# An eight-core encoder layer: the SWA logits and the halo's ranking move into the top-k search, the output projection is summed mixer by mixer, and the weights get three more slots

## The chip, the cores and the metric

The kernel runs on all 8 cores of one Trainium2 chip. Each core computes 128 of the 1024 tokens. The time is the device time of the slowest core, in microseconds (us); lower is better.

## The reference, cut to what matters

One layer: a token-mixing sub-layer with four mixers side by side (gMLP, sparse attention with a top-k of 256 keys, pooling, sliding-window attention), then a gated feed-forward stage with a causal convolution. Everything is float32, with D = 1024 and D_FF = 2816.

```python
h = rms_norm(x, norm1_g) * (1 + sc1) + sh1            # sh, sc, g: six parts of silu(c) @ w_ada + b_ada
za, zq, zk, zv, zqi, zki, zwi, zc, zdq, zdk, zdv = split(h @ w_in)
# A, gMLP: u * (W_s LN(v) + b) over blocks of 128 positions
u, v = split(gelu(za)); ya = u * (masked_ws @ layer_norm(v) + bs)
# B, DSA: index scores choose 256 keys for each query
score = sum_h wi[h] * relu(qi[h] . ki) ; idx = top_k(score, 256)
logits = q . k[idx] / 8 + rel_bias ; yb = softmax(logits) @ v[idx]
# C, pooling: trailing means over 2, 4, 8, 16 positions minus identity, times a small matrix
yc = (pooled @ pool_w) * pool_scale
# D, SWA: a band of 128 keys, with one learned sink a head
e = exp(dq . dk / 8 + bias - m) ; yd = (e / (e.sum() + exp(sink - m))) @ dv
y = rms_each_mixer([ya, yb, yc, yd]) * mix_out_g ; x = x + g1 * (y @ w_out)
h = rms_norm(x, norm2_g) * (1 + sc2) + sh2
a, gate = split(h @ w_up) ; x = x + g2 * ((gelu(causal_conv3(a) + cb) * gate) @ w_down)
out = rms_norm(x, final_g)
```

## The kernel before, in words

**Tokens.** A core holds its own 128 tokens as the last rows of the sequence and two tokens ahead of them, the halo, since the convolution of the feed-forward stage reads them. Tensors of own tokens and halo are 130 columns wide. The halo has its own small copy of each mixer; its 896 possible keys are 14 blocks of 64 (`HB`), and its 2 x 4 heads stand in a few rows of one tile.

**Weights.** All weights come in units of 128 x 1024 float32 (512 KB) in the order of the list `RING`, issued by the sync queue; a unit may be loaded once the one before it in its slot is used (`unit_used`). The ring has 6 slots; 4 more are free once the split input tiles are done with, and the feed-forward stage uses all 10 (`FFN_SLOTS`). The modulation weights w_ada go through 5 side slots. GpSimd multiplies such a unit with the spread condition (`ada_product`, L543), ScalarE sums it (`ada_sum`, L715) and then issues the load of the next unit into the same slot (L662).

**Instruction order.** Every engine runs one list that is written out by hand; a wait holds all that stands behind it on that engine. The stages that bear on the change are these.

- *Index scores and search.* VectorE finds each query's 256th score bit by bit: `search(high, ...)` over the upper 16 bits, `search(low_half, ...)` over the lower 16, each step one pass over 1024 scores with a count (`verdicts`, L1100) and two short operations. Then it counts equal scores and writes the choice into `score` (last operation L1159).
- *Keys and values.* Meanwhile TensorE computes them from parts split in two: `norm_high` on ScalarE makes `h_hi`, `norm_low` on GpSimd makes `h_lo` (L554), one for each of 8 tiles.
- *Ranking of the halo's keys.* Each of the 14 blocks' own scores is compared with all 896 (`compare` and `count` on ScalarE, L773 and L779). VectorE adds the ties and the block itself behind the search (L1168 to L1178) and writes what is chosen into `rank_t`.
- *Projections and logits* on TensorE (L1457, L1465): q, the DSA logits of four heads, dq, dk, dv, SWA logits, c, halo logits, and the gMLP input.
- *Masks.* `mask(hd)` (L1163 to L1165) bars the keys that weren't chosen in one head and takes the maximum; ScalarE's exponential, TensorE's transposes (`turn`) and products with the values (`values`) follow.
- *Mixer outputs.* Rows `y` are squared and summed by ScalarE, scaled by VectorE (`norm_mixers`), transposed by TensorE and copied as features `y_t` (`features_out`, L901). The output projection multiplies each of 8 units with 8 tiles of `y_t` (`project`).
- *Feed-forward stage.* Its first up-projection is the first row of L1781 on `h`; pairs of tiles are then computed in turn.

## Time and profile before

| | before |
|---|---|
| two runs | 382.5 and 390.79 us, median 386.65 |
| the profiled execution | 383.24 us, with a span of 381.4 us on its slowest core |
| busy share of the span: TensorE, its weight loads | 78%, 66% |
| VectorE, ScalarE, GpSimd | 74%, 62%, 49% |
| mean granted TensorE clock of the two dies | 0.925 and 0.931 |
| moved by DMA | 84.26 MB, 221 GB/s over the span |

The span runs from the first to the last instruction of the slowest core. The shares are averages over stages of different kinds. The page cuts the span into 40 slices of 9.5 us; TensorE is busy less than half of a slice at the start, between 153 and 172 us, and between 191 and 200 us. Between 153 and 172 us VectorE is busy over 90%. The DMA engines move nothing between 162 and 181 us, and are busy 90% or more in most slices of the feed-forward stage.

### The profile page before, as it was taken

Reading aid. Unit: us, or ns where it says so; the run is one execution under the profiler, and the core shown is the slowest. Engines: PE = TensorE matmul, PEld = TensorE weight load, DVE = VectorE, ACT = ScalarE, POOL = GpSimd, SP = SyncE. Lnnn points to the kernel's source line nnn. Section 1 sums busy time; section 2 is a strip of 40 time slices with the busy share of each in tenths; the row PEclk is TensorE's granted clock in tenths of the full one; section 3 lists DMA queues with packets and bytes.
Section 4 is the critical chain, followed back from the end, with each engine's and each line's share of the span. In section 5 each row is a group of like instructions: output and inputs, shape, how many; then the busy total and the mean of one; then the engine's idle time right before and its main releaser. Section 6 shows DMA issues by size and latency. Waiting matters only on the chain.

```text
span 381.4 us, 5226 instructions; the slowest of 8 cores (377.9 to 381.4 us)
## 1 busy us (share of the span) xinstructions
PE 299.4 (78%) x1858; PEld 251.8 (66%) x1858; DVE 281.4 (74%) x451; ACT 236.9 (62%) x428; POOL 186.7 (49%) x117
## 2 busy tenths in 40 slices
PE   3447997878999786018849979776998899999992
PEld 1043654457998576005849969765987798988981
DVE  0768845999999999996965551476788777777774
ACT  3667895748878774006555876265776675665563
POOL 2045857998988097002999341916238122222200
PEclk9999998999899989557969977999999899999997
DMA  8999999973003989400755568868896999999501
GB/s 217 316 349 335 309 325 240 254 250 106 1 2 105 259 310 281 150 0 0 242 179 185 162 226 274 280 192 263 300 310 247 332 317 330 296 314 308 210 2 56
DMA packets 26860, 84.26 MB, mean 221 GB/s; under 512 B 3993, under 2 KB 6689, under 8 KB 26834
## 3 DMA queue, kind: packets, MB, share of 16 engines
q1 hardware_dynamic: 22400, 69.48, 57.0%
q10 hardware_dynamic: 4434, 14.45, 12.2%
q8 instruction: 15, 0.25, 0.3%
q14 instruction: 11, 0.09, 0.1%
HBM read 83.35 MB, written 0.56 MB: 220 GB/s over the span
## 4 chain that ended last, share of the span: by engine, by line
DVE 42%; PE 30%; ACT 15%; issue 7%; DMA 4%; POOL 1%; SPq 0%; DVEq 0%; ACTq 0%
DVE verdicts L1100 12%; PE ps L1694 4%; DMA h<-in_x 4%; PE ps L1439 4%; ACT down_hi L971 4%; DVE down_lo L1340 4%; ACT gate_hi L926 3%; DVE act_lo L1335 2%; PE ps L1781 2%; PE ps L1728 2%; DVE search_row L1117 2%; DVE search_row L1116 2%; PE ps L1592 2%; ACT ps L753 1%; PE ps L1603 1%
## 5 line engine op out<-in xcount | busy, mean ns | idle before, releaser
L543 POOL TENSOR_TENSOR side<-side,cond 128x1024 f32<-128x1024 f32 x32 | 80.5, 2535 | 26.0 <-DMA side<-in_w 25.7
L715 ACT ACTIVATE side<-side 128x1024 f32<-128x1024 f32 x32 | 33.7, 1052 | 11.4 <-POOL side L543 8.1
L648 POOL TENSOR_TENSOR gate_lo<-ring,gate_hi 128x1024 fp32r<-128x1024 f32 x6 | 15.1, 2520 | 34.0 <-ACT gate_hi L926 34.0
L648 POOL TENSOR_TENSOR gate_lo<-more_slots,gate_hi 128x1024 fp32r<-128x1024 f32 x5 | 12.4, 2476 | 37.5 <-ACT gate_hi L926 37.5
L951 ACT ACTIVATE conv<-ps,conv_w 128x128 f32<-128x128 f32 x22 | 10.0, 457 | 29.5 <-DVE ps L1316 29.5
L1340 DVE TENSOR_TENSOR down_lo<-ring,down_hi 128x1024 fp32r<-128x1024 f32 x13 | 24.9, 1922 | 4.6 <-ACT down_hi L971 4.6
L1728 PE MATMUL ps<-gate_hi,h_hi 128*128 128x256 f32 x88 | 25.7, 292 | 0.8 <-issue 0.7
L1728 PE MATMUL ps<-gate_hi,h_lo 128*128 128x256 f32 x88 | 25.5, 289 | 0.0
L1728 PE MATMUL ps<-gate_lo,h_hi 128*128 128x256 f32 x88 | 25.4, 289 | 0.0
L1751 PE MATMUL ps<-down_hi,act_hi 128*128 128x512 f32 x42 | 18.5, 440 | 6.7 <-DVE act_lo L1335 6.6
L1781 PE MATMUL ps<-h,ring 128*128 128x130 f32 x192 | 23.4, 275 | 0.0
L1781 PEld LDWEIGHTS ps<-h,ring 128*128 128x128 f32 x192 | 22.8, 190 | 0.3
L1781 PE MATMUL ps<-h,more_slots 128*128 128x130 f32 x160 | 19.9, 278 | 2.4 <-ACT h L941 2.4
L1603 PE MATMUL ps<-k,q_halo 128*128 128x448 f32 x8 | 5.7, 852 | 20.4 <-DVE rank_t L1178 20.4
L824 ACT ACTIVATE logit<-logit,sneg 128x1024 f32<-128x1024 f32 x4 | 4.6, 1146 | 27.2 <-DVE sneg L1165 27.2
L1781 PEld LDWEIGHTS ps<-h,more_slots 128*128 128x128 f32 x160 | 19.3, 190 | 2.9 <-issue 2.6
L1100 DVE TENSOR_SCALAR_CACHE_REDUCE verdicts<-low_half,search_row 128x1024 bf16<-128x1024 uint16 x16 | 20.5, 1279 | 0.6
L1100 DVE TENSOR_SCALAR_CACHE_REDUCE verdicts<-high,search_row 128x1024 bf16<-128x1024 int16 x16 | 20.4, 1275 | 0.5
L554 POOL TENSOR_TENSOR h_lo<-h,h_hi 128x1024 fp32r<-128x1024 f32 x8 | 19.1, 2393 | 2.9 <-PE ps L1518 1.5
L1465 PEld LDWEIGHTS ps<-ring,h 128*128 128x128 f32 x160 | 18.8, 197 | 1.8 <-ACT halo_logit L833 1.7
L1457 PE MATMUL ps<-h,ring 128*128 128x130 f32 (+2 forms) x112 | 17.1, 313 | 3.4 <-DMA ring<-in_w 3.2
L1465 PE MATMUL ps<-ring,h 128*128 128x128 f32 x160 | 18.9, 280 | 1.0 <-ACT halo_logit L833 1.0
(349 smaller groups left out, 933.8 us busy)
## 6 DMA issues: line engine op xcount, KB each, us to landing
ring<-in_w SPq DMA_DIRECT2D x62, 512.0 KB, 7.6
more_slots<-in_w SPq DMA_DIRECT2D x28, 512.0 KB, 7.1
side<-in_w ACTq DMA_DIRECT2D x27, 512.0 KB, 5.3
h<-in_x SPq DMA_DIRECT2D x4, 1024.0 KB, 12.3
side<-in_w SPq DMA_DIRECT2D x7, 512.0 KB, 18.0
ring<-in_w SPq DMA_DIRECT2D x3, 1024.0 KB, 21.4
more_slots<-in_w SPq DMA_DIRECT2D x2, 1024.0 KB, 22.5
bias<-f_dram SPq DMA_DIRECT2D x1, 2048.0 KB, 13.7
```

The costliest lines, as they stand in the source:

```text
L543: pool.tensor_tensor(slot(unit), slot(unit), cond[:], ALU.mult).then_inc(ada_weighted, 1)
L554: pool.tensor_tensor(r(h_lo[:, kk % 2]), h[:, kk], h_hi[:, kk % 2], ALU.subtract).then_inc(h_lo_ready, 1)
L648: pool.tensor_tensor(r(gate_lo[u][:, 1]), slot(("gate", 2 * p + 1)), gate_hi[u][:, 1], ALU.subtract).then_inc(gate_low_odd, 1)
L715: act.activation(t, t, ACT.Copy, accum_out=ada[:, c:c + 1]).then_inc(ada_rest_summed, 1)
L971: act.activation(r(down_parts(f)[0]), slot(("down", f)), ACT.Copy).then_inc(down_hi_ready, 1)
L1100: vlink(dve.tensor_scalar(verdicts[:], keys, limit, None, op, ALU.add, accum_out=found[:]))
L1340: dve.tensor_tensor(r(lo), slot(("down", f)), hi, ALU.subtract).then_inc(down_split, 1)
L1457: mm = pe.matmul(bank(b, c0, n), part(unit, kk), h[:, kk, cols], start=(kk == 0), stop=(kk == KD - 1))
L1465: mm = pe.matmul(bank(*place_of(t), P), h[:, kk, tok:tok + P], part(unit, kk), start=(kk == 0), stop=(kk == KD - 1))
L1728: mm = pe.matmul(bank(2, 0, W).rearrange("p (i c) -> p i c", i=2), r(tokens[:, kk]), r(weights[:, :, P * kk:P * kk + P]), start=(kk + n == ...
L1751: pe.matmul(ps[:, 6 + b], r(act_hi[:, u]), r(hi), start=(f == 0), stop=False)
L1781: mm = pe.matmul(bank(f % 2, 0, L), part(unit, kk), h2[:, kk], start=(kk == 0), stop=(kk == KD - 1))
```

## The change

What it does, by engine:

- **VectorE.** The low half of the search is cut in two: `search(low_half, 15, 7)`, then the SWA logits with bias, maximum and negation for own tokens and halo, then `search(low_half, 6, 0)`. The sum of the halo's ties stands behind `search(high, 13, 0)`. The comparisons, counts and sums of the ranking that stood behind the search are gone from VectorE. Ahead of mask 0 now stands a wait for all SWA exponentials, then two reciprocals and a scaling. The halo's logits are read from PSUM with their bias in one operation, between masks 1 and 2.
- **GpSimd.** It makes the 14 equality comparisons of the ranking, the product with `before`, and later the choice itself. The bias of the SWA logits is added one place later. Products of the modulation weights stand at other places: 4 ahead of the low halves instead of 5, and now 10 to 13 behind the pool mixer.
- **ScalarE.** `count` now includes the block itself in its second sum. The gMLP input is copied through Gelu ahead of q and the DSA logits; the SWA exponentials stand ahead of the DSA exponentials. Squares and roots are taken for pooling and SWA first, then for gMLP, then for DSA. Six modulation sums (18 to 23) stand ahead of the last four feature copies. A side slot's next load is issued one sum later.
- **TensorE.** The order of the projections is dq, dk, dv, SWA logits, c, gMLP input, q, DSA logits, halo logits. The logits of two heads go through two pairs of banks. The output projection runs in three passes over its 8 units: the features of pooling and SWA (4 to 7), of gMLP (0, 1), of DSA (2, 3), with two units in each bank.
- **Loads.** All slots get an entry in a table `PLACE`; 3 spare slots are added, the DSA logits and their bias trade places in memory, and the feed-forward stage has 13 slots instead of 10.

**GpSimd between the SWA bias and the end of the low halves.** `h_lo` is a low half, `side` a modulation product, `rank_t` the halo's ties. Before:

```order
L578 TENSOR_TENSOR swa_bias<-swa_bias,swa_bias_in 128x1024
L554 TENSOR_TENSOR h_lo<-h,h_hi 128x1024 x2
L543 TENSOR_TENSOR side<-side,cond 128x1024
L554 TENSOR_TENSOR h_lo<-h,h_hi 128x1024 x2
L543 TENSOR_TENSOR side<-side,cond 128x1024
L554 TENSOR_TENSOR h_lo<-h,h_hi 128x1024 x2
L543 TENSOR_TENSOR side<-side,cond 128x1024 x3
L593 MEMSET ws_t 64x4x64
L599 COPY q_halo<-q 64x2 x4
L605 TENSOR_TENSOR logit<-logit,bias 128x1024 x4
L609 COPY dq_halo<-dq 64x2 x4
```

Changed:

```order
L583 TENSOR_TENSOR swa_bias<-swa_bias,swa_bias_in 128x1024
L558 TENSOR_TENSOR h_lo<-h,h_hi 128x1024
L592 TENSOR_SCALAR rank_t<-s_91,own 128x64 x14
L558 TENSOR_TENSOR h_lo<-h,h_hi 128x1024
L595 TENSOR_TENSOR rank_t<-rank_t,before 128x896
L558 TENSOR_TENSOR h_lo<-h,h_hi 128x1024 x2
L547 TENSOR_TENSOR side<-side,cond 128x1024
L558 TENSOR_TENSOR h_lo<-h,h_hi 128x1024
L547 TENSOR_TENSOR side<-side,cond 128x1024 x3
L606 MEMSET ws_t 64x4x64
L612 COPY dq_halo<-dq 64x2 x4
```

Fourteen comparisons and a product of 896 columns now stand between the low halves, and the bias of the SWA logits behind the first of them; one product of the modulation weights is left between them where there were two.

**ScalarE from the last projections' copies to the exponentials.** `side` is a modulation sum, `in_w` the load it issues, `gu` and `vn` the two parts of the gMLP input. Before:

```order
L715 ACTIVATE side,ada<-side 128x1024
L662 DMA side<-in_w 128x1024
L824 ACT_TABLE_LOAD
L824 ACTIVATE logit,ssum<-logit,sneg 128x1024
L763 ACTIVATE zc<-ps 128x292
L824 ACTIVATE logit,ssum<-logit,sneg 128x1024
L833 ACTIVATE halo_logit<-ps 128x896
L824 ACTIVATE logit,ssum<-logit,sneg 128x1024
```

Changed:

```order
L737 ACTIVATE side,ada<-side 128x1024
L684 DMA side<-in_w 128x1024
L786 ACT_TABLE_LOAD
L786 ACTIVATE gu<-ps 128x512
L786 ACTIVATE vn<-ps 128x512
L786 ACTIVATE q<-ps 128x260
L844 ACTIVATE logit<-ps 128x1024 x4
L850 ACT_TABLE_LOAD
L850 ACTIVATE swa_logit,ssum<-swa_logit,sneg 128x257 x4
L852 ACTIVATE swa_halo_logit,ssum<-swa_halo_logit,sneg 128x129
```

The DSA exponentials followed a table load directly. Now the table is loaded for the gMLP input, then come q and the logits of four heads, a second table load, and the SWA exponentials.

**GpSimd around the addition of the DSA bias.** `logit<-logit,bias` is that addition. Before:

```order
L599 COPY q_halo<-q 64x2 x4
L605 TENSOR_TENSOR logit<-logit,bias 128x1024 x4
L609 COPY dq_halo<-dq 64x2 x4
L543 TENSOR_TENSOR side<-side,cond 128x1024 x3
L615 TENSOR_TENSOR halo_logit<-halo_logit,halo_bias 128x896
L543 TENSOR_TENSOR side<-side,cond 128x1024 x5
L623 TENSOR_SCALAR zc<-zc,flag 128x18 x2
```

Changed, from the last row of the pool mixer:

```order
L647 COPY pool_halo<-zc 128x2
L547 TENSOR_TENSOR side<-side,cond 128x1024 x4
L655 COPY q_halo<-q 64x2 x4
L661 TENSOR_TENSOR logit<-logit,bias 128x1024 x4
L547 TENSOR_TENSOR side<-side,cond 128x1024 x10
```

The addition stood ahead of the pool mixer (whose first row is `zc<-zc,flag`) and of eight modulation products; it now stands behind the mixer and four products.

The diff, cut to what these parts touch:

```diff
-IN_UNITS = ("ki", "qi0", "qi1", "k0", "k1", "v0", "v1", "q0", "q1", "dq0", "dq1", "dk", "dv", "c0", "c1",
-            "a0", "a1", "a2", "a3")
+IN_UNITS = ("ki", "qi0", "qi1", "k0", "k1", "v0", "v1", "dq0", "dq1", "dk", "dv", "c0", "c1",
+            "a0", "a1", "a2", "a3", "q0", "q1")
...
 SLOTS = 6
+SPARES = 3
+MORE_SLOTS = 4
...
-RING = [("ada", c) for c in ADA_FIRST] + PE_UNITS[3:N_IN + SLOTS] + ffn_loads()
+LOADS_IN = ("k0", "k1", "v0", "v1", "dq0", "dq1", "c0", "dk", "dv", "c1", "a0", "a1", "a2", "a3", "q0", "q1")
+RING = [("ada", c) for c in ADA_FIRST] + [("in", n) for n in LOADS_IN] + [("out", j) for j in range(N_OUT)] + ffn_loads()
...
+PLACES_IN = (R[4], R[5], R[0], R[1], X[0], X[1], X[2], R[2], R[3], R[5], R[0], R[1], R[4], X[0], X[1], R[2])
+PLACES_OUT = (R[3], X[2], R[5], R[0], R[1], R[4], X[0], X[1])
+PLACES_FFN = (*M, R[2], R[3], X[2], R[5], R[0], R[1], R[4], X[0], X[1])
+PLACE = {RING_FROM + n: place for n, place in enumerate(PLACES_IN + PLACES_OUT)}
...
+                    sp.wait_ge(logits_biased, HEADS)
+                before_it = [m for m in range(RING_FROM, n) if PLACE[m] == PLACE[n]]
+                if before_it:
+                    sp.wait_ge(*unit_used(before_it[-1]))
+                elif PLACE[n][0] == "ring":
...
+            norm_low(2)
...
+            for i in range(HB):
+                ins = pool.tensor_scalar(t_b[:, i], s2_b[:, i], own[:, i:i + 1], None, ALU.is_equal)
...
+            pool.tensor_tensor(t_b, t_b, before[:].unsqueeze(1).to_broadcast([P, HB, 64]), ALU.mult).then_inc(ties_counted, 1)
...
+            pool.wait_ge(keys_ranked, 2 * HB - 1)
...
+            pool.tensor_tensor(t_b, chosen[:].unsqueeze(2).to_broadcast([P, HB, 64]), own_col[:].unsqueeze(1).to_broadcast([P, HB, 64]),
+                               ALU.mult).then_inc(chosen_ready, 1)
+            ada_products(8, 10)
...
+            ada_products(10, 14)
+
+            pool.wait_ge(unit_out, OUT["q"])
...
+            pool.wait_ge(bias_loaded, 16)
+            for hd in range(HEADS):
+                pool.wait_ge(logits_out, hd + 1)
+                pool.tensor_tensor(logit[:, hd], logit[:, hd], backwards(bias[:, hd]), ALU.add).then_inc(logits_biased, 1)
+
+            for j in range(14, LATE):
                 ada_product(j)
...
+                n = SIDE_AT["ada", c] - 1 + SIDE_SLOTS
+                if j and n < len(SIDE):
+
+                    act.wait_ge(ada_rest_summed, j)
                     load_side(n)
...
+            ada_sums(FIRST_SUMS, FIRST_SUMS + 2)
+            rank(KD + 1, KD + 2)
...
+            ada_sums(FIRST_SUMS + 2, 7)
+            copy_out("c1", zc[:], ps[:, 0].rearrange("p (t c) -> p t c", t=2)[:, :, 0:ZC])
+            ada_sums(7, 12)
+
+
+            copy_out("a3", gu[:], ps[:, 6:8, 0:W], ACT.Gelu_apprx_tanh)
+            copy_out("a3", vn[:], ps[:, 6:8, W:], ACT.Gelu_apprx_tanh)
+            copy_out("q1", q[:], ps[:, 1].rearrange("p (t c) -> p t c", t=2)[:, :, 0:L])
+
...
-            logits_copied(0)
-            logits_copied(1)
...
+            ada_sums(12, 13)
+
...
+            exponentials(0)
...
+            exponentials(1)
+            turned_out(0)
+            act.wait_ge(halo_max, 1)
+            act.activation(halo_logit[:], halo_logit[:], ACT.Exp, bias=sneg[:, 3, 0:1], accum_out=ssum[:, 3, 0:1]).then_inc(halo_exp, 1)
...
+            exponentials(2)
+            act.wait_ge(halo_turned, 1)
+            act.activation(halo_pt[:].rearrange("p t e -> p (t e)"), flat[:, 0:HK], ACT.Copy).then_inc(halo_pt_ready, 1)
+            exponentials(3)
+            turned_out(2)
+            ada_sums(13, 15)
+            turned_out(3)
+
...
+            squares(1, ((1, 2), (0, 2)))
+            squares(2, ((1, 3), (0, 3)))
...
+            ada_sums(15, 18)
+            squares(3, ((0, 1),))
+            act.wait_ge(y_turned, 1)
+            for g in range(4, KD):
+                features_out(g, bank(3, P * (g - 4), P))
+            squares(4, ((0, 0), (1, 0)))
+            mixer_roots(slice(0, 1), 7)
+            squares(5, ((1, 1),))
+            mixer_roots(slice(1, 2), 8)
+            ada_sums(18, LATE)
+            act.wait_ge(y_turned, 3)
             for g in range(2):
-                features_out(g, bank(0, P * g, P))
+                features_out(g, bank(3, P * g, P))
+            act.wait_ge(y_turned, 5)
...
+            dve.wait_ge(ties_counted, 1)
+            dve.tensor_reduce(beaten[:, 3], t_b, AX, ALU.add).then_inc(ties_counted, 1)
...
-            vlink(dve.tensor_tensor(t_b, s2_b, own_i, ALU.is_gt))
-            vlink(dve.tensor_reduce(beaten[:, 2], t_b, AX, ALU.add))
-            vlink(dve.tensor_tensor(t_b, s2_b, own_i, ALU.is_equal))
-            vlink(dve.tensor_tensor(t_b, t_b, before[:].unsqueeze(1).to_broadcast([P, HB, 64]), ALU.mult))
-            vlink(dve.tensor_reduce(beaten[:, 3], t_b, AX, ALU.add))
-            vlink(dve.tensor_tensor(beaten[:, 0:2], beaten[:, 0:2], beaten[:, 2:4], ALU.add))
-            vlink(dve.tensor_tensor(beaten[:, 0], beaten[:, 0], beaten[:, 1], ALU.add))
-            vlink(dve.tensor_scalar(chosen[:], beaten[:, 0], float(TOPK), 1.0, ALU.is_lt, ALU.subtract))
-
-            dve.tensor_tensor(t_b, chosen[:].unsqueeze(2).to_broadcast([P, HB, 64]), own_j, ALU.mult).then_inc(chosen_ready, 1)
...
+            search(low_half, 15, 7)
...
+            search(low_half, 6, 0)
...
+            dve.wait_ge(keys_ranked, 2 * HB - 1)
...
             dve.wait_ge(swa_exp, HEADS + 1)
...
             dve.tensor_scalar(swa_halo_logit[:, 0:P], swa_halo_logit[:, 0:P], srec[:, 1, 0:1], None, ALU.mult).then_inc(swa_halo_scaled, 1)
+            mask(0)
+            mask(1)
...
+            dve.wait_ge(logits_done, HEADS + 1)
...
+            vlink(dve.scalar_tensor_tensor(out=halo_logit[:].rearrange(halves, b=2), in0=ps[:, 4:6, 0:HK // 2], scalar=HD ** -0.5,
+                                           in1=backward_halves, op0=ALU.mult, op1=ALU.add))
...
+            mask(2)
+            mask(3)
...
-            norm_mixers(slice(1, 4), 1)
...
-            pe.wait_ge(logits_out, 3)
+                by_feature(f"dq{i}", 0, 256 * i, slice(L0, S), L).then_inc(unit_done, 1)
             loaded("dk")
-            by_feature("dk", 4, 0, slice(PREV, S), 2 * P).then_inc(unit_done, 1)
...
             for t in range(2):
-                mm = pe.matmul(bank(4, 0, P), dq_halo[:, t], dk[:, 0:P], start=(t == 0), stop=(t == 1))
+                mm = pe.matmul(bank(5, 0, P), dq_halo[:, t], dk[:, 0:P], start=(t == 0), stop=(t == 1))
             mm.then_inc(swa_logits_done, 1)
...
                 loaded(f"c{i}")
-                by_feature(f"c{i}", 6, 256 * i, slice(ZC0, S), ZC).then_inc(unit_done, 1)
+                by_feature(f"c{i}", 0, 256 * i, slice(ZC0, S), ZC).then_inc(unit_done, 1)
...
+            for i in range(4):
+                loaded(f"a{i}")
+                by_token(f"a{i}", lambda t: (6 + t, P * i), (PREV, HK))
...
+            for i in range(2):
+                loaded(f"q{i}")
+                by_feature(f"q{i}", 1, 256 * i, slice(L0, S), L).then_inc(unit_done, 1)
...
+            pe.wait_ge(halo_rows_ready, 2 * HEADS)
+            pe.wait_ge(chosen_ready, 1)
...
+            features(slice(4, KD), 3, 4, 1)
...
+            pe.wait_ge(y_t_ready, 5)
+            pe.wait_ge(dsa_pt_out, HEADS)
+            for g in range(N_OUT):
+                project(g, range(4, KD))
+            features(slice(0, 2), 3, 4, 3)
+            pe.wait_ge(y_t_ready, 8)
+            for g in range(N_OUT):
+                project(g, range(2))
+            pe.wait_ge(y_ready, 4)
+            features(slice(2, 4), 5, 4, 5)
+            pe.wait_ge(y_t_ready, 11)
+            for g in range(N_OUT):
+                project(g, range(2, 4)).then_inc(unit_done, 1)
```

## Rows read from the trace of the kernel before

**Rows 1.** The page, part 4: the chain that ended last, shares of the span by engine.
```profile
DVE 42%; PE 30%; ACT 15%; issue 7%; DMA 4%; POOL 1%; SPq 0%; DVEq 0%; ACTq 0%
```

**Rows 2.** Stretches (us): busy time of each engine, granted clock, DMA share, GB/s.
```profile
160.00:170.00 10.00, 0.00 (x1) 0.03 (x1) 9.66 (x12) 0.00 (x0) 0.00 (x0) 0.50 0.00 0
194.00:196.00 2.00, 0.43 (x2) 0.43 (x3) 1.97 (x4) 0.87 (x4) 1.80 (x3) 0.50 0.45 182
...
200.00:202.00 2.00, 2.00 (x21) 2.00 (x20) 0.00 (x0) 1.98 (x3) 1.69 (x4) 1.00 0.90 244
320.00:340.00 20.00, 19.67 (x148) 18.70 (x149) 14.91 (x28) 12.89 (x23) 4.96 (x2) 1.00 1.00 325
```

**Rows 3.** VectorE's timeline, 161 to 207 us: start us, us, engine, line, operation.
```profile
161.24 1.23 DVE L1159 TENSOR_TENSOR score<-score,barred 128x1024 f32<-128x1024 f32 x1
...
167.00 1.09 DVE L1173 TENSOR_REDUCE beaten<-rank_t 128x14 f32<-128x896 f32 x1
...
169.76 1.22 DVE L1163 SCALAR_TENSOR_TENSOR logit<-score,logit 128x1024 f32<-128x1024 f32 x1
...
185.32 2.08 DVE L1163 SCALAR_TENSOR_TENSOR logit<-score,logit 128x1024 f32<-128x1024 f32 x1
...
188.68 0.15 DVE L1165 TENSOR_SCALAR sneg<-smax 128x1 f32<-128x1 f32 x1
...
206.44 2.81 DVE L1222 TENSOR_TENSOR vn<-vn,ln_mean 128x512 f32<-128x512 f32 x1
```

**Rows 4.** TensorE's timeline at the end of the projections.
```profile
248.31 1.95 PE L1714 MATMUL ps<-sq,ones 128*128 128x130 f32 x16
252.71 1.46 PE L1781 MATMUL ps<-h,more_slots 128*128 128x130 f32 x9 [2.45 <-ACT h L941]
```

**Rows 5.** GpSimd's groups by shape, 100 to 262 us: count, busy us, mean ns, idle before.
```profile
L623 POOL TENSOR_SCALAR zc<-zc,flag 128x18 f32<-128x18 f32 x2 | 0.9, 470 | 0.2
...
L630 POOL TENSOR_TENSOR win<-win 128x143 f32<-128x143 f32 x1 | 0.4, 423 | 0.1
```

**Rows 6.** GpSimd's timeline: start us, us, engine, line, operation.
```profile
95.72 2.40 POOL L554 TENSOR_TENSOR h_lo<-h,h_hi 128x1024 fp32r<-128x1024 f32 x1 [0.64 <-ACT h_hi L727]
...
195.14 1.04 POOL L623 TENSOR_SCALAR zc<-zc,flag 128x18 f32<-128x18 f32 x2
...
204.02 7.47 POOL L543 TENSOR_TENSOR side<-side,cond 128x1024 f32<-128x1024 f32 x3 [0.18 <-POOL pool_halo L638]
217.75 2.37 POOL L543 TENSOR_TENSOR side<-side,cond 128x1024 f32<-128x1024 f32 x1 [6.27 <-DMA side<-in_w]
```

**Rows 7.** TensorE's timeline, 105 to 197 us.
```profile
105.58 0.63 PE L1535 MATMUL ps<-h_lo,key_hi 128*128 128x512 f32 x2
...
119.71 3.73 PE L1457 MATMUL ps<-h,ring 128*128 128x130 f32 x32
123.92 3.81 PE L1552 MATMUL ps<-k,q 64*128 64x512 f32 x16 [0.48 <-ACT q L763]
...
195.57 1.75 PE L1620 MATMUL ps<-ident,halo_logit 128*128 128x128 f32 x7 [5.89 <-DVE halo_logit L1201]
```

**Rows 8.** ScalarE's timeline (ACTq: a load that it issues).
```profile
117.67 1.04 ACT L773 ACTIVATE versus<-s,own_neg 128x896 bf16<-128x896 f32 x1
...
119.78 1.00 ACT L763 ACTIVATE k<-ps 128x1024 f32<-128x1024 f32 x1
...
147.34 1.28 ACT L824 ACT_TABLE_LOAD   x1 [0.40 <-ACT side L715]
...
194.29 0.49 ACT L855 ACTIVATE swa_logit<-swa_logit,sneg 128x257 f32<-128x257 f32 x1
...
203.08 0.60 ACT L763 ACTIVATE gu<-ps 128x512 f32<-128x512 f32 x1
...
212.60 0.33 ACTq L662 DMA_DIRECT2D side<-in_w  x1
```

**Rows 9.** The page, part 6: loads by line, count, KB each, median us to landing.
```profile
side<-in_w SPq DMA_DIRECT2D x7, 512.0 KB, 18.0
```

556 lines of the change are left out of this document (240 added, 316 removed).

## The prediction, as it was put on record

> **What bounds the kernel now.** I read the page first, then the chain of waits, then the timelines of the four engines from 84 to 262 us, short stretches where the clock matters, and last the waits of the feed-forward stage. In the shares of the chain VectorE leads with 42% and TensorE has 30% [rows 1]: no engine is the bound throughout. From 160 to 170 us VectorE is busy 9.66 of 10 us with the end of the search and the ranking of the halo's keys, and TensorE does nothing [rows 2]. The search ends at 162.5 us, the ranking at 169.8, the last mask at 188.8, and only then come the SWA logits [rows 3]. From the last mask to the first up-projection, 252.7 us, it takes 63.9 us, and from there to the end of the span 128.7 us [rows 4]. What the change works on is the stretch from 162.5 to 252.7 us. The feed-forward stage shows no wait of TensorE for a transfer, and TensorE is busy 98% of 320 to 340 us [rows 2].
>
> The sum is made against the profiled execution, 383.24 us with a span of 381.4. The two runs shown give 382.5 and 390.79; their median, 386.65, lies 3.4 us above it.
>
> **The search.** It gets 4.8 us of work that stood behind it: the tie sum 1.1, and the SWA block 3.7 (two operations of 1024 columns at 1.2, six short ones at about 0.2) [rows 3]. It is over at 167.4 us. With 0.9 us for two reciprocals and a scaling the masks could start at 168.3 instead of 169.8. But VectorE now waits for all five SWA exponentials ahead of mask 0, and these stand behind the DSA logits on ScalarE.
>
> **GpSimd's new work.** Fourteen comparisons of 64 columns have no row. The same form on 18 columns takes 470 ns. Another form takes 423 ns on 143 columns and 2.40 us on 1024, which would be 0.25 us on 64; the 18-column row with 46 more columns gives 0.57 [rows 5, 6]. So the bounds are 3.5 and 8.0 us, and I take 470 ns, the nearest row: 6.6 us. They stand ahead of the low half of tile 4. The low half of tile 3 ended at 98.1; with the bias addition ahead of it it ends at 99.9, the comparisons at 106.5, tile 4 at 108.9. TensorE asked for it at 105.6, so keys and values end 3.3 us late, at 123.0 instead of 119.7 [rows 6, 7].
>
> **ScalarE.** The tie product (2.1) comes ahead of the next low half, so the tenth comparison starts 3.4 us late, and two sums and a wait for product 5 go ahead of it (3.5): 117.7 becomes 124.6. From there four comparisons with their counts at 2.2, a short last one 1.5, three copies of 1024 columns at 1.0, three small ones at 0.3: ranking ends at 138.8 [rows 8].
>
> **Back to GpSimd.** Five small operations (1.7) and one of 896 columns (2.1): 142.6. Two products 4.8, the pool mixer 8.9 (from 195.1 to 204.0), two more products 4.8: 161.1 [rows 6]. ScalarE must sum product 11 before it may copy the gMLP input: 1.5, a table load 1.3, two Gelu copies 1.1 (0.60 the larger), the copy of q 0.4: 165.4 [rows 8]. On TensorE a projection of two tiles takes 3.7 (the pair q0, q1), and the others are of that size, with c 12% wider: dq, dk and dv 11.2, SWA logits 1.8, c 4.2, the four gMLP inputs 14.8, q 3.7, together 35.7 from 123.0 [rows 7]. It is ready at 158.7 and waits 6.7 us.
>
> **The clock.** After an idle stretch of 5.9 us TensorE was granted 0.50 from 194 to 196 us and 1.00 only from 200 us [rows 2, 7]. So the four heads of DSA logits take 1.9 each instead of 0.95 (3.81 for four): 7.6, the last copy 1.0: 174.0. Another table load 1.3, five exponentials 2.5, VectorE's 0.9: **mask 0 starts at 178.7**, 8.9 later than before, though the search was over at 167.4. With the clock full it is 175, with the comparisons at their low end 176, with both 172.
>
> **Masks.** Four at 2.6, the halo now as one operation from PSUM and a maximum 2.3, and 0.86 twice, because GpSimd works beside masks 0 and 1 (the first operation of a mask took 1.22 alone and 2.08 beside GpSimd): 14.4, last mask at 193.1 against 188.8 [rows 3]. The Trainium skill, SBUF — State Buffer, section Who interferes with whom, says that a VectorE instruction with two SBUF inputs and a GpSimd instruction that reads SBUF exclude each other for a whole instruction; an estimate by it, a full GpSimd operation of 2.4 us for each of the two masks, would be 3 us more.
>
> **From the last mask to the feed-forward stage.** ScalarE sets it. Exponential, transposes and the last probabilities, with two sums between: 8.4, 201.5. Four squares, a table load, two roots 3.7; three sums 4.5; a square and four feature copies 1.7; the squares and roots of gMLP and DSA with 0.8 of waiting 2.8: 214.2. Then come **six sums ahead of the last four feature copies**. A side slot is refilled once the sum before it is done; its load lands 5.2 us later (issued 212.60, product 217.75), the product takes 2.4, the sum 1.5 [rows 6, 8]. Two sums are ready (3.0), the last comes 9.1 later plus 0.9 behind its neighbour: 227.2. TensorE has the first 32 passes (7.4) behind it by then and idles. Feature copies 0.6, 16 passes partly at half speed 6.2 (3.7 at full), the third transposes and copies 1.6, the last 16 passes 3.7, squares and norm 4.4 as before: **the first up-projection at 243.7 against 252.7** [rows 4].
>
> **Feed-forward stage: nothing.** Five units wait in slots ahead of it, and the other eight slots come free in the last pass, 8 us before it starts. A pair of tiles needs six units, 3.15 MB, 9.7 us at the 325 GB/s of 320 to 340 us, and the first of them are wanted some 8 us into the stage [rows 2]. So thirteen slots cover the transfers as ten did, and there is no wait to win back. The 128.7 us stay.
>
> Sum: 252.7 − 243.7 = 9.0 off; 383.2 − 9.0 = **374.2 us**. Less than 2% (7.7 us, to 375.6) is about what a measurement of this kernel can't tell from no change.
>
> **Rivals.**
> - *The logits come in time.* If GpSimd's short operations are quick, or TensorE keeps its clock, mask 0 waits for the search alone: at 168.3, 10.4 us earlier, 363.8 at best, 366 with a part of the second wait kept. For it: several terms are short operations without a row. Against it: product 11 behind the pool mixer is the order, not a guess. Chance 0.20.
> - *GpSimd and VectorE hold each other up.* The centring of the gMLP values took 2.81 us for 512 columns beside GpSimd, where a mask's first operation does 1024 in 1.22 alone [rows 3]. If the two masks, the centring, its square and three scalings each wait like that, it costs 6 us more: 380. The skill's rule above would make this case, and the traces show both sizes. Chance 0.12.
> - *The feed-forward stage gives it back.* Eight slots are filled from 8 us ahead of its start, where the first six loads began 15 us ahead before. If the first pairs of tiles wait for weights, 1 to 3 us each, the 9 us are gone: 383. Against it is the sum above. Chance 0.10.
> - *Slower: the six sums.* The seven side loads that the sync queue issued into a crowded transfer took 18.0 us in the median [rows 9]. Two rounds of side loads stand ahead of the last feature copies; at 12.8 us more each that is 25.6 on top: 400. It is slower by over 2% once a side load takes more than 5.2 + (9.0 + 7.7) / 2 = 13.6 us. Only a few weight loads are due then, so 0.06.
>
> My forecast has 0.52, from 368 (comparisons at the low end, clock full once) to 381 (half clock through the projections, about 5, and two stalls of 1 us that I don't see); 0.30 of it lies below 375.6. With the first rival that makes 0.50 for faster; 0.44 for no change (0.22, 0.12 and 0.10); 0.06 for slower. The range, 364 to 386, leaves out the best of the first rival and the slower case.
>
> **What would show it.** Right, if TensorE idles 5 to 9 us ahead of the first DSA logits and mask 0 waits for the SWA exponentials at about 179; if the comparisons take 0.4 to 0.6 us each and keys and values end at 122 to 125; if ScalarE waits for products ahead of the last feature copies; if the first up-projection stands at 240 to 248 and 127 to 130 us follow it. Wrong, if mask 0 follows the search at once; if a weight load shows up as a wait in the feed-forward stage; if masks take over 3.5 us each; if the last six sums end more than 16 us after the DSA root.

## The result

| | before | changed |
|---|---|---|
| median of the timed runs | 390.11 us (10 runs, 382.5 to 392.13) | 401.08 us (11 runs, 398.65 to 402.31) |
| ratio | 1 | 1.040, 95% interval 1.033 to 1.047 |
| the profiled execution, its span | 383.24 us, 381.4 | 398.45 us, 396.6 |
| busy share: TensorE, its weight loads | 78%, 66% | 78%, 66% |
| VectorE, ScalarE, GpSimd | 74%, 62%, 49% | 70%, 59%, 51% |
| moved by DMA | 84.26 MB, 221 GB/s | 84.26 MB, 212 GB/s |

The change made the kernel 4% slower, where 374.2 us was forecast. The ratio leaves disturbed runs out, so it isn't the ratio of the two medians: in the later rounds the kernel before took 384.7 to 384.8 us in the three runs in which every core had a granted clock over 0.91, and 389.6 to 397.1 us in the others. The medians of the two dies are 14.4 and 12.7 us longer than before, so neither die stands out. The view of spans and mean granted clocks, two cores and the medians of the two dies:

```profile
core 3: 396.6 us, clock 0.902
core 4: 383.6 us, clock 0.925
...
die 0 (median of its cores): 393.6 us, clock 0.904
die 1 (median of its cores): 391.5 us, clock 0.913
```

Since all eight cores run the same program, their stages can be read one by one. The table gives the median over the cores for each stage of the two profiled executions, worked out from the timelines: from the first product of keys and values to the last, to the start of mask 0, to the end of the last mask, to the last pass of the output projection, to the first up-projection, and to the end.

| stage, us | before | forecast | changed (lowest to highest core) |
|---|---|---|---|
| keys and values | 36.2 | 39.5 | 41.2 (40.5 to 43.9) |
| to mask 0 | 48.7 | 55.7 | 56.7 (54.5 to 57.9) |
| the masks | 18.7 | 14.4 | 15.4 (15.4 to 16.1) |
| to the end of the projection | 59.4 | 46.2 | 48.1 (43.2 to 48.6) |
| to the first up-projection | 4.2 | 4.4 | 10.5 (10.4 to 10.5) |
| feed-forward stage | 128.7 | 128.7 | 138.1 (135.7 to 139.9) |

From keys and values to the end of the projection each stage is within 2 us of its forecast, each on the long side, 5.6 us together. The two large misses are in the stages on which the forecast spent least: 6.1 us ahead of the first up-projection and 9.4 in the feed-forward stage. Together that is 21 of the 24 us between 374.2 and the profiled 398.45.

**The feed-forward stage.** TensorE's timeline of the changed kernel, core 3 (start us, us, engine, line, operation, then in brackets the idle time before and what ended it):

```profile
236.00 1.24 PE L1694 MATMUL ps<-y_t,ring 128*128 128x130 f32 x4 [5.73 <-ACT y_t L907]
...
257.27 4.96 PE L1793 MATMUL ps<-h,more_slots 128*128 128x130 f32 x26 [6.83 <-ACT h L958]
...
287.61 0.35 PE L1740 MATMUL ps<-gate_hi,h_hi 128*128 128x256 f32 x1 [4.32 <-issue]
...
306.91 0.55 PE L1740 MATMUL ps<-gate_hi,h_hi 128*128 128x256 f32 x1 [7.24 <-issue]
```

Ahead of the two passes of the gate (L1740) it waited 4.32 and 7.24 us. The profile calls this "issue", but GpSimd's timeline of the same core, which begins here with four rows of earlier stages, shows who is late:

```profile
84.02 2.38 POOL L547 TENSOR_TENSOR side<-side,cond 128x1024 f32<-128x1024 f32 x1 [3.42 <-DMA side<-in_w]
...
100.82 5.80 POOL L592 TENSOR_SCALAR rank_t<-s,own 128x64 f32<-128x64 f32 x14
...
157.60 13.59 POOL L547 TENSOR_TENSOR side<-side,cond 128x1024 f32<-128x1024 f32 x4 [0.18 <-POOL pool_halo L647]
...
247.28 9.26 POOL L547 TENSOR_TENSOR side<-side,cond 128x1024 f32<-128x1024 f32 x4
265.44 2.48 POOL L670 TENSOR_TENSOR gate_lo<-ring,gate_hi 128x1024 fp32r<-128x1024 f32 x1 [8.90 <-ACT gate_hi L943]
281.82 2.39 POOL L547 TENSOR_TENSOR side<-side,cond 128x1024 f32<-128x1024 f32 x1 [13.90 <-DMA side<-in_w]
284.16 3.35 POOL L670 TENSOR_TENSOR gate_lo<-ring,gate_hi 128x1024 fp32r<-128x1024 f32 x1
```

At 281.82 a modulation product starts after 13.90 us of waiting for its load. The gate's low half (L670) stands behind it on GpSimd; it ends at 287.5, and TensorE's pass starts at 287.61. The second wait ended at 306.91, and the low half of 303.42, behind another product that waited for its load, ends at 306.8. In the kernel before, core 0, GpSimd's timeline has at this place a product and the next low half:

```profile
262.35 3.35 POOL L543 TENSOR_TENSOR side<-side,cond 128x1024 f32<-128x1024 f32 x1
270.47 2.49 POOL L648 TENSOR_TENSOR gate_lo<-more_slots,gate_hi 128x1024 fp32r<-128x1024 f32 x1 [4.77 <-ACT gate_hi L926]
```

The product had no wait for its load, and the low half waited for ScalarE's high half alone. ScalarE's timeline of the changed kernel, core 3 (ACTq: a load that it issues), gives the reason. Its first row is sum 23, the last one ahead of the stage; the next side load behind it is issued at 276.75, at the first modulation sum inside the feed-forward stage.

```profile
234.28 1.06 ACT L737 ACTIVATE side<-side 128x1024 f32<-128x1024 f32 x1 [1.25 <-POOL side L547]
...
276.74 0.38 ACT L1007 ACTIVATE gate_rows<-ps 128x256 f32<-128x256 f32 x1 [0.37 <-PE ps L1740]
276.75 0.33 ACTq L684 DMA_DIRECT2D side<-in_w  x1
277.02 1.05 ACT L737 ACTIVATE side<-side 128x1024 f32<-128x1024 f32 x1
```

A side slot's load is now issued one sum later. The load of the product that stands between the first two low halves of the stage was issued by sum 23, ahead of the stage. Now sum 24 issues it, and this sum stands behind the first pair of tiles on ScalarE: it starts at 277.02, sum 23 at 234.28. Behind it the sums come in twos, one two for each pair of tiles, so the next load that waits "one sum" waits from 279.42 to 292.53, and the product that needs it ends the second wait above. From the issue at 276.75 to the product at 281.82 it is 5.1 us, as in [rows 6, 8]: the load isn't slow, it is asked for late.

**Ahead of the feed-forward stage, and ahead of mask 0.** VectorE's timeline of the changed kernel, core 3, answers to [rows 3]:

```profile
162.52 3.18 DVE L1195 SCALAR_TENSOR_TENSOR equal<-run,search_row,equal 128x1024 f32<-128x1024 f32 x1
165.73 3.25 DVE L1196 SCALAR_TENSOR_TENSOR score<-score,search_row,equal 128x1024 f32<-128x1024 f32 x1
169.01 3.25 DVE L1197 TENSOR_TENSOR score<-score,barred 128x1024 f32<-128x1024 f32 x1
181.25 0.18 DVE L1207 RECIPROCAL srec<-ssum 128x4 f32<-128x4 f32 x1 [8.99 <-ACT swa_halo_logit L852]
...
182.83 3.37 DVE L1201 SCALAR_TENSOR_TENSOR logit<-score,logit 128x1024 f32<-128x1024 f32 x1
...
249.71 2.26 DVE L1319 TENSOR_SCALAR scale_g<-mod 128x8 f32<-128x8 f32 x1
252.01 2.26 DVE L1320 TENSOR_TENSOR scale_g<-scale_g,norm_g 128x8 f32<-128x8 f32 x1
...
255.30 1.39 DVE L1324 SCALAR_TENSOR_TENSOR h<-x,scale_g,rms 128x130 f32<-128x130 f32 x1
```

The last three operations on the score take 3.2 us each, where they took 1.2. They run from 162.5 to 172.3, beside four products that GpSimd needs 13.59 us for, where three took 7.47 in [rows 6]. This did not hold mask 0: the score was ready at 172.3, and VectorE then waited 8.99 us for the SWA exponentials (6.7 to 11.9 us on the eight cores). Mask 0 starts at 182.83 and its first operation takes 3.37. Between 249.7 and 254.3 two operations on 8 columns take 2.26 each. They run beside the four products that GpSimd started at 247.28. In the kernel before, the same two took 0.17 each.

The exponentials come late because q does, and q because its copy stands behind the sum of product 11 on ScalarE. TensorE's timeline of the same core at two waits, the one inside keys and values and the one ahead of the DSA logits:

```profile
109.09 1.22 PE L1549 MATMUL ps<-h_lo,key_hi 128*128 128x512 f32 x2 [3.70 <-POOL h_lo L558]
...
168.53 2.08 PE L1596 MATMUL ps<-k,q 64*128 64x512 f32 x4 [8.59 <-ACT q L786]
```

Products 10 and 11, the first two of the four at 157.60, took 2.74 and 4.32 us, beside VectorE's running sum over the equal scores, which itself took 4.32 us instead of 2.29. Behind the first of the two waits, stretches of core 3 (busy time of TensorE, its weight loads, VectorE, ScalarE and GpSimd, then granted clock, DMA share, GB/s):

```profile
109.00:112.00 3.00, 2.91 (x11) 2.71 (x12) 2.86 (x7) 2.88 (x5) 3.00 (x3) 0.50 0.02 5
118.00:124.00 6.00, 6.00 (x47) 5.67 (x46) 5.82 (x8) 5.93 (x15) 6.00 (x4) 1.00 0.21 68
```

TensorE came back at half clock (1.2 GHz), so the wait cost more than its own length: the tile behind it took 6.65 us, later tiles 4.24. On the six cores that waited 3.1 to 3.7 us there, this tile took 5.7 to 6.7 us.

### The profile page after: what moved, and what is told of

It reads as the page before. It is cut to its first block, busy times and chain, and to the rows that moved or that the text cites. A ratio compares the mean times of both kernels' runs of the same rounds, so it can differ in the third digit from the quotient of the medians.

```text
span 396.6 us, 5242 instructions; the slowest of 8 cores (383.6 to 396.6 us)
## 1 busy us (share of the span) xinstructions
PE 309.4 (78%) x1858; PEld 261.9 (66%) x1858; DVE 276.9 (70%) x446; ACT 235.5 (59%) x430; POOL 202.4 (51%) x137
## 2 busy tenths in 40 slices
DMA packets 26860, 84.26 MB, mean 212 GB/s; under 512 B 3993, under 2 KB 6689, under 8 KB 26834
## 4 chain that ended last, share of the span: by engine, by line
PE 23%; ACT 13%; DVE 11%; issue 7%; POOL 5%; DMA 1%; DVEq 0%; ACTq 0%; POOLq 0%
PE ps L1793 5%; PE ps L1740 4%; ACT down_hi L988 3%; ACT gate_hi L943 3%; POOL side L547 3%; DVE down_lo L1354 2%; PE ps L1694 2%; PE ps L1763 2%; PE ps L1596 1%; PE ps L1622 1%; PE ps L1628 1%; DMA side<-in_w 1%; PE ps L1765 1%; PE ps L1764 1%; ACT conv L968 1%
## 5 line engine op out<-in xcount | busy, mean ns | idle before, releaser
L547 POOL TENSOR_TENSOR side<-side,cond 128x1024 f32<-128x1024 f32 x32 | 85.7, 2700 | 53.0 <-DMA side<-in_w 52.8
L1740 PE MATMUL ps<-gate_hi,h_hi 128*128 128x256 f32 x88 | 27.3, 310 | 11.6 <-issue 11.6
L670 POOL TENSOR_TENSOR gate_lo<-more_slots,gate_hi 128x1024 fp32r<-128x1024 f32 x5 | 13.3, 2667 | 35.3 <-ACT gate_hi L943 35.3
L1740 PEld LDWEIGHTS ps<-gate_hi,h_hi 128*128 128x128 f32 x88 | 18.9, 215 | 12.8 <-issue 12.4
L1740 PE MATMUL ps<-gate_hi,h_lo 128*128 128x256 f32 x88 | 26.9, 306 | 0.0
L1740 PE MATMUL ps<-gate_lo,h_hi 128*128 128x256 f32 x88 | 26.9, 306 | 0.0
L670 POOL TENSOR_TENSOR gate_lo<-ring,gate_hi 128x1024 fp32r<-128x1024 f32 x5 | 13.1, 2629 | 24.5 <-ACT gate_hi L943 24.5
L1354 DVE TENSOR_TENSOR down_lo<-ring,down_hi 128x1024 fp32r<-128x1024 f32 x10 | 20.2, 2020 | 3.7 <-ACT down_hi L988 3.7
L1793 PE MATMUL ps<-h,more_slots 128*128 128x130 f32 x112 | 15.4, 298 | 6.8 <-ACT h L958 6.8
L1453 PE MATMUL ps<-h,w_keys 128*128 128x512 f32 x32 | 17.7, 681 | 2.6 <-ACT h L728 2.6
L1793 PEld LDWEIGHTS ps<-h,more_slots 128*128 128x128 f32 x112 | 15.0, 213 | 7.2 <-issue 7.0
L1793 PE MATMUL ps<-h,ring 128*128 128x130 f32 x160 | 19.6, 275 | 0.0
L525 POOL TENSOR_TENSOR ring<-ring,cond 128x1024 f32<-128x1024 f32 x3 | 7.0, 2357 | 24.5 <-DVE sq_sum L1050 21.0
L1740 PEld LDWEIGHTS ps<-gate_lo,h_hi 128*128 128x128 f32 x88 | 19.0, 216 | 0.4
L1740 PEld LDWEIGHTS ps<-gate_hi,h_lo 128*128 128x128 f32 x88 | 18.8, 214 | 0.0
```

Of the source, the lines that this page charges most:

```text
L547: pool.tensor_tensor(slot(unit), slot(unit), cond[:], ALU.mult).then_inc(ada_weighted, 1)
L670: pool.tensor_tensor(r(gate_lo[u][:, 1]), slot(("gate", 2 * p + 1)), gate_hi[u][:, 1], ALU.subtract).then_inc(gate_low_odd, 1)
L1354: dve.tensor_tensor(r(lo), slot(("down", f)), hi, ALU.subtract).then_inc(down_split, 1)
L1453: mm = pe.matmul(ps[:, 2 + b], w_keys[:, kk], h[:, kk, 512 * b:512 * b + 512], start=kk == 0, stop=kk == KD - 1)
L1740: mm = pe.matmul(bank(2, 0, W).rearrange("p (i c) -> p i c", i=2), r(tokens[:, kk]), r(weights[:, :, P * kk:P * kk + P]), start=(kk + n == ...
L1793: mm = pe.matmul(bank(f % 2, 0, L), part(unit, kk), h2[:, kk], start=(kk == 0), stop=(kk == KD - 1))
```

## Experiments

Each was made on the changed kernel, if nothing else is said. Experiments 1 to 4, 5 to 7, and 8 and 9 ran on three different chips, with four or five runs each, and the runs of one kernel lie 2 to 10 us apart in experiments 1 to 6. So verdicts rest on the stages, read on eight cores each: in experiments 1 to 5 all eight lie outside the changed kernel's eight in the stage in bold (in experiment 4 less plainly, as single cores of experiments 2 and 6, which lack its edit, come down to 41.7 and 41.5 us there). The stages of all profiled executions, medians over the cores in us:

| | keys, values | to mask 0 | masks | to end of projection | to up-projection | feed-forward | median time |
|---|---|---|---|---|---|---|---|
| before | 36.2 | 48.7 | 18.7 | 59.4 | 4.2 | 128.7 | 390.1 |
| before, once more | 36.2 | 49.6 | 17.8 | 59.6 | 4.2 | 129.0 | 389.6 (one run) |
| changed | 41.2 | 56.7 | 15.4 | 48.1 | 10.5 | 138.1 | 401.1 |
| 1 own side loads | 43.4 | 59.9 | 16.2 | 46.8 | 10.5 | **129.8** | 396.1 |
| 2 products ahead | 43.7 | 60.5 | 15.4 | 44.7 | **6.4** | 139.7 | 398.5 |
| 3 products behind | 43.9 | **48.0** | 16.9 | 49.2 | 10.5 | 139.2 | 400.9 |
| 4 two sums later | 44.4 | 60.7 | 15.4 | **38.6** | 10.5 | 139.6 | 400.0 |
| 5 comparisons behind | **36.9** | 58.1 | 15.4 | 44.8 | 10.5 | 139.3 | 398.3 |
| 6 side loads earlier | **41.3** | 57.1 | 15.4 | 46.5 | 10.5 | 139.8 | 398.6 |
| 7 all six | 35.6 | 50.6 | 16.9 | 49.2 | 7.6 | 128.7 | 376.0 |
| 8 and sums off the SWA copy | 35.1 | 50.7 | 16.9 | 41.9 | 8.1 | 129.3 | 374.8 |
| 9 all six, ten slots | 35.0 | 50.6 | 16.9 | 46.6 | 7.8 | 129.0 | 378.7 |

### 1. Each sum issues the load of its own slot

```diff
-                n = SIDE_AT["ada", c] - 1 + SIDE_SLOTS
-                if j and n < len(SIDE):
-                    act.wait_ge(ada_rest_summed, j)
+                n = SIDE_AT["ada", c] + SIDE_SLOTS
+                if n < len(SIDE):
+                    act.wait_ge(ada_rest_summed, j + 1)
                     load_side(n)
```

> The changed kernel, but ScalarE issues a side slot's next load right behind the sum that frees it, as before the change, not one sum later. Theory A (the late side loads hold GpSimd, and GpSimd holds the gate's low half): the product that waited 13.9 us for its load at 281.8 us starts without such a wait, TensorE's two waits of 4.3 and 7.2 us in the feed-forward stage shrink to under 2 each, the stretch from the first up-projection to the end takes 128 to 131 us instead of 139.3, and the median is 390 to 393 us against 401. Rival B (the new table of slots delays the weights): the two waits of TensorE stay over 3 us each, the stretch stays at 137 to 140 us, the median at 399 to 402.

The feed-forward stage takes 129.8 us (128.7 to 130.4 on the eight cores; 138.1 without the edit). Core 5, GpSimd's timeline with the product and the low half of the same places, then TensorE's with its longest wait for a gate:

```profile
274.63 3.32 POOL L547 TENSOR_TENSOR side<-side,cond 128x1024 f32<-128x1024 f32 x1
282.71 2.47 POOL L670 TENSOR_TENSOR gate_lo<-ring,gate_hi 128x1024 fp32r<-128x1024 f32 x1 [4.76 <-ACT gate_hi L942]
```

```profile
303.03 0.35 PE L1739 MATMUL ps<-gate_hi,h_hi 128*128 128x256 f32 x1 [1.94 <-issue]
```

The product starts without a wait, the low half again waits for ScalarE's high half by the 4.76 us of the kernel before, and the longest wait at a gate is 1.94 us. The median falls to 396.13, less than the 390 to 393 that theory A gave, because keys and values and the stretch to mask 0 took 2 to 3 us more each in this execution (experiment 6 is about that). The rival, the table of slots, is out: it wasn't touched, and the stage came back.

### 2. Four products ahead of the gate's first low half

```diff
             for p in range(NF // 2):
+                if p == 0:
+                    for _ in range(4):
+                        ada_product(rest.pop(0))
                 pool.wait_ge(gate_hi_ready, 2 * p + 2)
```

> The changed kernel, but GpSimd makes the first four modulation products of the second 24 (24 to 27) ahead of the first low half of the gate, not behind it. Theory A (VectorE's short operations ahead of the feed-forward stage wait for those products): the three operations on 8 to 16 columns that took 2.31, 2.26 and 2.26 us take under 0.3, and from the last pass of the output projection to the first up-projection it takes 4.5 to 6 us instead of 10.5; median 395 to 397 against 401. Rival B (the squares and the root on ScalarE set that stretch, the short operations are hidden): the short operations shrink but the stretch stays at 9 to 10.5, median 400 to 402.

VectorE's and GpSimd's timelines, core 0:

```profile
252.05 2.31 DVE L1314 TENSOR_TENSOR mod<-ada,b_ada 128x8 f32<-128x8 f32 x1
...
256.69 0.17 DVE L1322 TENSOR_SCALAR scale_g<-mod 128x8 f32<-128x8 f32 x1
256.90 0.17 DVE L1323 TENSOR_TENSOR scale_g<-scale_g,norm_g 128x8 f32<-128x8 f32 x1
...
259.33 2.21 DVE L1327 SCALAR_TENSOR_TENSOR h<-x,scale_g,rms 128x130 f32<-128x130 f32 x8
```

```profile
236.63 13.89 POOL L547 TENSOR_TENSOR side<-side,cond 128x1024 f32<-128x1024 f32 x6 [3.04 <-DMA side<-in_w]
251.90 2.44 POOL L673 TENSOR_TENSOR gate_lo<-more_slots,gate_hi 128x1024 fp32r<-128x1024 f32 x1 [1.37 <-ACT gate_hi L946]
```

All six products of that time now run in one piece, and end before the gate's first low half. The stretch takes 6.4 us on six cores and 6.6 on two, instead of 10.5; 4.5 to 6 was expected, since one of the three operations named kept its 2.31 us. The other two take 0.17 us, the eight scalings L1327 take 2.21 where they took 3.24. The squares and the root had been ready. The median, 398.5, fell by less than was expected. The rest of the stretch is 2.2 us more than before the change. On VectorE the modulation addition, 8 columns, took 2.31 us at 252.05, beside the gate's low half on GpSimd at 251.90, and the eight residual sums stand behind it. That this is the rest was read from these two rows and not tried.

### 3. Products 10 to 13 behind the bias of the DSA logits

```diff
-            ada_products(10, 14)
             pool.wait_ge(unit_out, OUT["q"])
-            pool.wait_ge(ada_weighted, 14)
+            pool.wait_ge(ada_weighted, 10)
...
-            for j in range(14, LATE):
+            for j in range(10, LATE):
                 ada_product(j)
...
-            ada_sums(7, 12)
+            ada_sums(7, 10)
...
-            ada_sums(12, 13)
+            ada_sums(10, 13)
```

> The changed kernel, but products 10 to 13 stand on GpSimd behind the addition of the DSA bias, and sums 10 and 11 on ScalarE behind the SWA exponentials. Theory A (these products hold VectorE's last three operations on the score and, by their sums, the copy of q): the three operations take 1.2 us each instead of 3.2, score is ready at 166 instead of 172, q is copied at 161 instead of 168.5, mask 0 starts at 172 to 175 instead of 182.8, the last mask ends 190 to 193 instead of 198.4, and the median is 393 to 396 against 401. Rival B (the products only move their cost: beside the masks they hold VectorE as long): mask 0 starts early, but masks take over 4 us each and the last mask ends after 196; median 399 to 401.

VectorE's timeline, core 7:

```profile
163.37 1.29 DVE L1194 SCALAR_TENSOR_TENSOR equal<-run,search_row,equal 128x1024 f32<-128x1024 f32 x1
164.69 1.28 DVE L1195 SCALAR_TENSOR_TENSOR score<-score,search_row,equal 128x1024 f32<-128x1024 f32 x1
166.01 1.22 DVE L1196 TENSOR_TENSOR score<-score,barred 128x1024 f32<-128x1024 f32 x1
174.28 0.18 DVE L1206 RECIPROCAL srec<-ssum 128x4 f32<-128x4 f32 x1 [7.05 <-ACT swa_halo_logit L851]
...
176.63 3.37 DVE L1200 SCALAR_TENSOR_TENSOR logit<-score,logit 128x1024 f32<-128x1024 f32 x1
```

TensorE's timeline of the same core, the first DSA logits:

```profile
163.34 1.99 PE L1595 MATMUL ps<-k,q 64*128 64x512 f32 x8 [0.48 <-ACT q L785]
```

From the end of keys and values to mask 0 it takes 48.0 us on every core within 0.2, instead of 56.7 (and 60 in the executions beside it). The same three operations take 1.29, 1.28 and 1.22. Theory A holds for mask 0, but by one of the two ways that it names: TensorE waits 0.48 us for q instead of 8.59, while VectorE still waits 7.05 us for the exponentials behind the short operations (6.5 to 7.4 on the eight cores), so the score set mask 0 in neither kernel. Part of rival B holds too: mask 0 still has 3.37 in its first operation, the four masks take 1.5 us more, and the median, 400.91 with runs from 396.7 to 406.8, does not show the gain. Sums 10 to 12 now stand ahead of the copy of the SWA transposes, and TensorE waits 12.79 us for that copy, the wait that experiments 7 and 8 are about. So the wait at mask 0 is shown; what it is worth by itself isn't.

### 4. Two of the six sums behind the first pair of feature copies

```diff
-            ada_sums(18, LATE)
+            ada_sums(18, 22)
             act.wait_ge(y_turned, 3)
             for g in range(2):
                 features_out(g, bank(3, P * g, P))
+            ada_sums(22, LATE)
```

> The changed kernel, but the last two of the six modulation sums (22 and 23) stand on ScalarE between the two pairs of the last feature copies, not ahead of both. Theory A (the wait for their products' loads held the second pass of the output projection): the second pass starts at 231 instead of 236, the last pass ends 4 to 5 us earlier, at 242, and the median is 396 to 398 against 401. Rival B (what follows is set by GpSimd's products, which stay): the projection ends at 242, but the first up-projection moves by less than 2 us; median 399 to 401.

TensorE's timeline at the second pass of the projection, core 2, answers to the row of 236.00 above:

```profile
235.76 0.71 PE L1695 MATMUL ps<-y_t,ring 128*128 128x130 f32 x4 [0.37 <-ACT y_t L907]
```

It is 0.37 us instead of 5.73. The second pass itself is shorter too, 3.7 us up to the transposes behind it instead of 5.9: from 236 to 239 us the granted clock is 1.00, where it was 0.50 in the changed kernel. From the last mask to the end of the projection it takes 38.6 us (34.6 to 42.7), against 43.2 to 48.6 on the cores of the changed kernel and medians of 44.7 and 49.2 in the two executions of experiments 2 and 3 that were made beside it. The median, 400.0, lies in rival B's range, but rival B's reason doesn't hold: the first up-projection still follows the projection by 10.5 us (8.8 on one core), so it moved with it. In the profiled execution the gain was taken back ahead of the masks, where keys and values and the stretch to mask 0 took 7.2 us more than in the profile of the change.

### 5. The comparisons of the ranking behind the low halves

```diff
-            for i in range(HB):
-                ins = pool.tensor_scalar(t_b[:, i], s2_b[:, i], own[:, i:i + 1], None, ALU.is_equal)
-            plink(ins)
             norm_low(4)
-            pool.tensor_tensor(t_b, t_b, before[:].unsqueeze(1).to_broadcast([P, HB, 64]), ALU.mult).then_inc(ties_counted, 1)
             norm_low(5)
             norm_low(6)
             ada_product(4)
             norm_low(7)
-            ada_products(5, 8)
+            ada_products(5, 6)
...
+            for i in range(HB):
+                ins = pool.tensor_scalar(t_b[:, i], s2_b[:, i], own[:, i:i + 1], None, ALU.is_equal)
+            plink(ins)
+            pool.tensor_tensor(t_b, t_b, before[:].unsqueeze(1).to_broadcast([P, HB, 64]), ALU.mult).then_inc(ties_counted, 1)
+            ada_products(6, 8)
...
             search(high, 13, 0)
-            dve.wait_ge(ties_counted, 1)
-            dve.tensor_reduce(beaten[:, 3], t_b, AX, ALU.add).then_inc(ties_counted, 1)
...
             search(low_half, 15, 7)
+            dve.wait_ge(ties_counted, 1)
+            dve.tensor_reduce(beaten[:, 3], t_b, AX, ALU.add).then_inc(ties_counted, 1)
```

> The changed kernel, but GpSimd's 14 comparisons and the tie product stand behind the last low half and product 5, and VectorE's tie sum behind search(low_half, 15, 7). Theory A (the comparisons hold the low halves, and so keys and values, and all behind them): keys and values take 37 to 40 us instead of 41 to 44, TensorE's wait for the low half of tile 4 (3.1 to 3.7 us) is gone, mask 0 comes 4 us earlier, and the median is 396 to 398 against 401. Rival B (ScalarE's sums and GpSimd's products behind them set mask 0, not keys and values): keys and values get shorter, but the stretch from their end to mask 0 grows by the same 4 us; median 400 to 402.

Keys and values take 36.9 us, within 1 us of before (35.0 to 37.6 on six cores; 38.6 and 40.2 on cores 2 and 3, which had a granted clock of 0.86). TensorE doesn't wait for a low half in them any more, and no tile behind that place takes over 4.8 us; its waits for a high half are 1.5 us at most. In the changed kernel the 14 comparisons took 5.80 us (the row of 100.82 above), 414 ns for each of 64 columns, between the 250 and 570 of the prediction. From there to mask 0 it takes 58.1 us, 1.4 more than in the profile of the changed kernel and 2 less than in experiments 2 and 4, so of rival B these runs show no more than that 1.4.

### 6. Two side loads earlier on the sync queue

```diff
                 if RING[n] == ("in", "dq0"):
                     load_sides(2, SIDE_SLOTS)
...
+                    sp.wait_ge(unit_done, 3)
+                    load_sides(SIDE_SLOTS, SIDE_SLOTS + 2)
                 if RING[n] == ("in", "c1"):
...
-                    sp.wait_ge(unit_done, 3)
-                    load_sides(SIDE_SLOTS, SIDE_SLOTS + 2)
```

> The changed kernel, but the sync queue issues the two side loads that products 3 and 4 need right behind the small parameters, as before the change, not behind five weight units and the bias loads. Theory A (product 3 waits for its load and holds the bias of the SWA logits, the low halves and keys and values): GpSimd's wait ahead of that product, 1.3 to 3.4 us in the profile of the change and up to 10.9 in the runs since, is under 1 us on all cores; keys and values take 40 to 41.5 us on all cores instead of 41 to 47; the median is 396 to 399 against 401. Rival B (TensorE would wait for ScalarE's and GpSimd's halves anyway): median 400 to 402.

In the profile of the change a product waits for its load at 84.02 (3.42 us), the fourth of those ahead of the low halves. On the eight cores of that execution it waits 0.4 to 7.3 us, in those of experiments 1 to 4 2.2 to 11.6 us, in the kernel before on none. With this edit it waits on no core (on two, the step behind it waited 1.90 and 5.56 us for the load of the SWA bias instead).

GpSimd's timeline, core 0:

```profile
72.58 10.22 POOL L547 TENSOR_TENSOR side<-side,cond 128x1024 f32<-128x1024 f32 x4
82.91 0.31 POOL L577 MEMSET swa_bias_in<- 128x256 f32 x1
```

Keys and values take 40.5 to 42.9 us, where experiments 1 to 4 have 41.0 to 48.6. So the wait for this load goes with the edit. The median of the stage doesn't: 41.3 for 41.2 in the profile of the change. What stays there on all eight cores is the wait for the low half behind the comparisons, 3.1 to 3.8 us, and the tile behind it at half clock, 5.9 to 6.9 us instead of 4.2. Experiment 5 takes these two away and wins the stage back alone, though its products still wait 1.0 to 5.2 us for the load. The load fits the scatter of the stage between executions, up to 7 us on a core, but no run proves that it is all of it.

### 7. All six edits

> The changed kernel with all six edits of these experiments at once: own side loads, four products ahead of the gate's first low half, products 10 to 13 behind the bias, two sums later, comparisons behind, side loads earlier. Theory A (the six costs are separate and add up): keys and values 37 to 39 us, from there to mask 0 48, masks 17, to the end of the projection 43 to 45, to the first up-projection 6.4, feed-forward stage 130; with 83 ahead of it a span of 365 to 369 us and a median of 368 to 375, faster than the kernel before by over 3%. Rival B (what is won early is lost to a wait behind it, above all to weight loads that now come too early or too late): a span over 377, median 380 or more.

The median is 375.99 us (375.46 to 380.31). Beside the 384.78 of the kernel before on this chip, in its one run with every core's clock over 0.91, the ratio is 0.977; the six others there took 390.2 to 397.1. The median of this experiment lies 1 us above what was expected, since the stretch to the end of the projection took 49.2 us and not 44, and that to mask 0 50.6 and not 48. Mask 0 now follows the search without a wait for the exponentials on any core. The reason is a wait of TensorE behind the SWA transposes, and ScalarE's three sums ahead of the copy of these transposes (TensorE, then ScalarE, core 4):

```profile
180.48 0.44 PE L1642 MATMUL ps<-ident,swa_halo_logit 128*128 128x128 f32 x1 [15.84 <-ACT swa_pt L872]
```

```profile
171.18 1.06 ACT L740 ACTIVATE side<-side 128x1024 f32<-128x1024 f32 x1 [7.29 <-POOL side L547]
...
174.46 1.06 ACT L740 ACTIVATE side<-side 128x1024 f32<-128x1024 f32 x1 [2.13 <-POOL side L547]
...
177.75 1.06 ACT L740 ACTIVATE side<-side 128x1024 f32<-128x1024 f32 x1 [2.14 <-POOL side L547]
...
179.31 1.02 ACT L872 ACTIVATE swa_pt<-ps 128x1024 f32<-128x1024 f32 x1 [0.41 <-ACT side L740]
```

### 8. And sums 10 to 12 off the SWA copy

```diff
-            ada_sums(10, 13)
...
+            ada_sums(10, 12)
             turned_out(1)
...
-            ada_sums(13, 15)
+            ada_sums(12, 15)
```

> The kernel with all six edits, and the modulation sums 10 and 11 on ScalarE behind the halo's exponential, 12 behind the copy of the third transposed head, not ahead of the copy of the SWA transposes. Theory A (the wait of these sums for their products, 7.3 and twice 2.1 us, holds the SWA copy and the first exponential): TensorE's wait of 15.8 us behind the SWA transposes splits and shrinks to under 10 in sum, the first exponential starts right behind mask 0 at 174 instead of 180, and the first pass of the output projection 3 to 6 us earlier; median 370 to 374 against 376. Rival B (the masks on VectorE, which end at 186, set the last heads and so the projection): the first exponential is early, the projection starts at the same time within 1.5 us; median 375 to 377.

TensorE's timeline at the same places, core 6:

```profile
169.02 0.48 PE L1642 MATMUL ps<-ident,swa_halo_logit 128*128 128x128 f32 x1 [4.37 <-DVE swa_halo_logit L1211]
175.03 1.97 PE L1624 MATMUL ps<-ident,logit 128*128 128x128 f32 x8 [5.54 <-ACT logit L860]
```

The wait of 15.84 us has become two of 4.37 and 5.54, and the projection ends 7.3 us earlier behind the masks. The median is 374.83, the ratio to the kernel before 0.955 (0.948 to 0.961). That is against the 390.4 to 393.9 us of the kernel before on this chip; against its 384.8 on the other two it would be 0.974. The gain over experiment 7 in the median, 1.2 us, is within its noise.

### 9. As experiment 7, with ten slots instead of thirteen

```diff
-PLACES_FFN = (*M, R[2], R[3], X[2], R[5], R[0], R[1], R[4], X[0], X[1])
+PLACES_FFN = (*M, R[2], R[3], R[5], R[0], R[1], R[4])
```

> The kernel with all six edits, but the feed-forward stage uses 10 slots, as before the change, not 13 (the three spare ones are left out of its table). Theory A (the slots bring the feed-forward stage nothing, since its transfers were covered): the stage takes 128.5 to 130.5 us as with 13, and the median is 375 to 378 against 376. Rival B (the spare slots cover the loads that now start later against the stage's start): TensorE waits for weight loads in the first pairs of tiles, the stage takes 132 us or more, and the median is over 379.

The stage takes 129.0 us with 10 slots and 128.7 with 13, and the ratio to the kernel before, on the same chip as in experiment 8, is 0.960 (0.955 to 0.965). On cores 0 and 1, with a granted clock of 0.87, the stage took 135.5 and 134.6 us. The median, 378.7, lies between the two theories, with such cores in three of the five runs; the other two took 375.0 and 376.0. The three slots bring the feed-forward stage nothing that these runs can tell.

### The kernel before, once more

> The kernel before, unchanged, profiled once more, since its profiled execution (383.24 us) lies below most of its runs (390). Theory A (the median run differs from the profiled one in the loads around 60 to 100 us): one of GpSimd's first five modulation products waits 2 us or more for its load, and the stretch of keys and values takes over 38 us instead of 36.2; masks, projections and feed-forward stage keep their 18.7, 59.4 and 128.7 us. Rival B (the clock or the weight loads of the late stages differ): keys and values at 36 to 37 us and a feed-forward stage over 131.

No product waited for its load, and keys and values took 36.2 us on all cores. So theory A is wrong: the median run isn't slow there. Cores 2 and 3 had a granted clock of 0.862 and 0.859, the others 0.918 to 0.931, and their feed-forward stage took up to 135.0 us. Rival B holds for these two cores, and the stages' medians over eight cores are those of the first profile within 1 us.

## Why the prediction was wrong

- **"Feed-forward stage: nothing"** is the step that failed by most: 138.1 us for 128.7. Its reasoning on the weight slots was right (experiment 9). But the prediction counted transfers of weights alone there. The edit that issues side loads one sum later was priced ahead of the stage and not inside it, where "one sum" is no longer 1.5 us: from sum 23 to sum 24 it is 43 us, and from the second sum of a pair of tiles to the first of the next 13. Experiment 1 gives 8.3 of the 9.4 us back.
- **"Squares and norm 4.4 as before"** was carried over without asking what runs beside it: 10.5. Of the 6.3 us over the 4.2 before, 4.1 are GpSimd's four products, which now fall on VectorE's short operations (experiment 2).
- **Keys and values:** 41.2 for 39.5. The comparisons were sized at 6.6 us and took 5.8, and TensorE's wait of 3.1 to 3.7 us behind them, on six of the cores, is the forecast's 3.3. What was put at nothing is the half clock behind this wait: a tile of 5.7 to 6.7 us where the others take 4.2. The prediction counted the half clock ahead of the DSA logits and in the last sixteen passes, but not here. A side load came late on the sync queue too, 0.4 to 7.3 us, but the stage keeps its 41.3 us without it (experiment 6). The prediction named the crowded transfer of such loads, but looked for it in the last six sums.
- **To mask 0:** 56.7 for 55.7, with the terms in other places. That VectorE would wait for the SWA exponentials was right: 8.99 us on core 3. TensorE idled 8.59 us ahead of the DSA logits there and 6.3 to 9.8 on the eight cores (5 to 9 forecast). Mis-sized on this path are the two products whose sums stand ahead of the copy of q: 4.8 us in the sum, 7.1 measured. VectorE's last three operations on the score, whose longer time was not costed at all, took 6 us more, but these ended inside the wait for the exponentials and cost mask 0 nothing. Both are the second rival's mechanism, at places that it didn't list.
- **Masks and the way to the projection:** 15.4 and 48.1 for 14.4 and 46.2. The wait for the products of the last sums was there, 5.73 us ahead of the second pass (experiment 4). From the last mask to the end of the projection 11.3 us are gained where 13.2 were forecast; no run separates the projection's part from that of the earlier SWA work.
- **The rivals.** GpSimd and VectorE holding each other up was given 0.12 and 6 us; on the path it cost about 2 ahead of the copy of q, 4 ahead of the up-projection, and more at the masks; the 6 at the score were covered. The third rival took 9 us back in the feed-forward stage; that the size fits is luck, as it named weight loads, and what came late were side loads. No case took two of them together, which is what came, and the one that ended slower needed side loads of over 13.6 us where 5.1 was seen.

The score's three operations have two SBUF inputs each. They took 3.2 us beside products and 1.3 without them, and with products moved off the score the price is gone (experiment 3). The rule of the Trainium skill, SBUF — State Buffer, section Who interferes with whom, that a VectorE instruction with two SBUF inputs and a GpSimd instruction that reads SBUF exclude each other, agrees with these rows. By an estimate from it, three such operations, each behind a product of 2.4 us, would be at most 7 us late; they were 6.

Of the signs that the prediction gave for being right, those up to the last feature copies came out, with mask 0 at 182.8 us on core 3 for 179; the two on the first up-projection (257.3 us for 240 to 248) and on the stage behind it (138.1 for 127 to 130) did not.

## What to carry to other kernels

Where an order written by hand gives one step a fixed distance from another ("issue the load one sum later"), walk that distance through every stage of the program: the same edit cost 8 us in the stage where the next sum stands 13 to 43 us away, and no more than the scatter where sums follow one another (from the masks to the end of the projection 46.8 us without the edit, 48.1 with it). When work is shifted to an idle engine, list what the other engines do in the very microseconds in which it now runs; a stage that the diff doesn't touch can lose as much as the touched one gains. And compare stages as medians over all cores: the stage that an edit aimed at moved on all eight cores where the total of the kernel scattered by 2 to 10 us. Last, an engine that slows down ahead of a wait costs nothing by itself: ask what the wait is for before its time is added up.

## What the runs showed of the hardware

- VectorE's operations on as few as 8 columns took 2.26 us each beside GpSimd's back-to-back products of 2.3 us, and 0.17 once the products stand elsewhere (experiment 2).
- Both sides pay: GpSimd's products took 3.3 us each beside the score's operations and 4.32 beside the running sum ahead of them, 2.35 to 2.5 alone. The running sum took 4.32 us on seven cores and 2.29 in experiment 3.
- TensorE came back at a granted clock of 0.50 from a wait of 3.70 us in keys and values, and had 1.00 again from 118 us at the latest (the stretches of core 3 above); the tile behind the wait took 6.65 us instead of 4.24.
- Low mean clocks come in neighbouring pairs of cores: in each of the 30 executions on record in which a core's mean granted clock was under 0.885, its neighbour's (0 and 1, 2 and 3, 4 and 5, 6 and 7) was too. In the second profile of the kernel before cores 2 and 3 had 0.86, with 0.92 to 0.93 on the others; in experiment 5 they had 0.863 and 0.857.
